# Gate and up projections of 18 feed-forward columns as seven quarter products in place of eight

### What is the reference?

```python
h2 = rms_norm(x, norm_ffn_pre[l])                       # 2048 tokens x 1024, on each core
f = (jax.nn.silu(h2 @ w_ffn_gate[l]) * (h2 @ w_ffn_up[l])) @ w_ffn_down[l]   # D_FF = 2816
x = x + rms_norm(f, norm_ffn_post[l])
```

### Which lines change?

For columns 4 to 21, tokens are taken as two pairs of 512-token blocks (k = 0, 1) and the 8 channel chunks as two halves. Gate and up weights by low and high channels are a 2x2 block matrix, activations by low and high channels and first and second token block are another. Their product is made by seven quarter products (4 matmuls of 128x128 by 128x512 each), with sums and differences of the blocks as operands, in place of eight. VectorE makes the operand sums in bf16: three sums and two in-place differences of 128x2048 for each k, and five of 128x512 for each column. ScalarE copies three intermediate banks to SBUF in f32, VectorE and GpSimd add them up to the four outputs, and silu and products give `hid` as before. The down weights lie in one tile for each column and are loaded in seven parts; the first four token tiles of the down projection begin with columns 0 to 13 over all 8 banks, and then take the rest. Of the diff, the new semaphore names are left out.

```diff
     ring, n[0] = list(range(8)), 0
-    for f, tb in left + [(f, tb) for f in range(4, NF) for tb in range(4)]:
+    for f, tb in left:
         block(f, tb, False)
     return out, tr, ffn, early, n_early, user
+SBLOCKS = [(f, k) for f in range(4, NF) for k in range(2)]
+WD_PARTS = [range(0, 5), range(5, 8), range(8, 11), range(11, 14), range(14, 17), range(17, 20), range(20, 22)]
+WD_FIRST = 14
...
-        hid = [bfv(o, 1024) for o in [A + f * 1024 for f in range(4)] + [A + 16384, A + 17408] +
-               [A + 19456 + f * 1024 for f in range(6)] + [O_OP + f * 1024 for f in range(10)]]
+        hid = [bfv(o, 1024) for o in [A + f * 1024 for f in range(4)] + [A + 16384, A + 17408, A + 18432] +
+               [A + 25600 + f * 1024 for f in range(3)] + [O_OP + f * 1024 for f in range(10)] + [O_C1, O_C1 + 1024]]
         sring = [f32v(O_C1 + 3072 + i * 512, 512) for i in range(4)]
-        Wd = bfv(A + 4096, 11264).rearrange("p (f d) -> p f d", f=NF)
-        xring3 = [f32v(O_HT + i * 1024, 1024) for i in range(4)]
-        tile3 = [f32v(O_HT + 4096 + i * 1024, 1024) for i in range(4)]
+        Hs = [[bfv(A + 4096 + (k * 3 + q) * 1024, 1024).rearrange("p (c t) -> p c t", c=4) for q in range(3)] for k in range(2)]
+        WS = [bfv(A + 19456 + i * 1792, 1792).rearrange("p (c f) -> p c f", c=28) for i in range(3)]
+        tiles = sring + [f32v(A + 10240 + i * 512, 512) for i in range(6)]
+        T1, T2, T3, TU, TZ = (tiles[2 * q:2 * q + 2] for q in range(5))
+        Wd = [bfv(o, 512) for o in [A + 14336 + c * 512 for c in range(4)] + [A + 24832] +
+              [A + 21248 + c * 512 for c in range(3)] + [A + 23040 + c * 512 for c in range(3)] +
+              [A + 4096 + c * 512 for c in range(6)] + [O_HT + c * 1024 for c in range(5)]]
+        xring3 = [f32v(A + 10240 + i * 1024, 1024) for i in range(4)]
+        tile3 = [f32v(o, 1024) for o in (O_C1 + 3072, O_C1 + 4096, A + 7168, A + 8192)]
...
-            pe.wait_ge(landed["wd"], 16 * 11)
+            def product(n, k, w4, rows, first):
+                for c in range(4):
+                    m = e.matmul(bank(k), lhsT=w4[:, c, :], rhs=rows[:, c, :], start=(first and c == 0), stop=False,
+                                 skip_group_check=True)
+                m.then_inc(done["m"], 1)
+            for n, (f, k) in enumerate(SBLOCKS):
+                W = WS[f % 3]
+                lo, hi = h2T[:, 0:4, :], h2T[:, 4:8, :]
+                t1, t2 = tok(2 * k), tok(2 * k + 1)
+                H1, H6, H7 = Hs[k]
+                q = 4 * (n % 2)
+                pe.wait_ge(done["asum"], 5 * (f - 4) + 5)
+                pe.wait_ge(done["bsum"], 5 * k + 5)
+                if n < 2:
+                    for j in range(4):
+                        bank_free(TAIL_USER[q + j])
+                if n >= 2:
+                    pe.wait_ge(done["up"], n - 1)
+                product(n, q, W[:, 16:20, :], H1, True)
+                if n >= 2:
+                    pe.wait_ge(done["hid1"], n - 1)
+                product(n, q + 3, W[:, 20:24, :], lo[:, :, t1], True)
+                if n >= 2:
+                    pe.wait_ge(done["zc"], n - 1)
+                    pe.wait_ge(done["u11"], n - 1)
+                product(n, q + 2, W[:, 0:4, :], lo[:, :, t2], True)
+                if n >= 2:
+                    pe.wait_ge(done["t"], n - 1)
+                product(n, q + 1, W[:, 8:12, :], H6, True)
+                pe.wait_ge(done["m1c"], n + 1)
+                product(n, q, W[:, 4:8, :], H7, False)
+                pe.wait_ge(done["m2c"], n + 1)
+                product(n, q + 3, W[:, 12:16, :], hi[:, :, t1], False)
+                pe.wait_ge(done["m3c"], n + 1)
+                product(n, q + 2, W[:, 24:28, :], hi[:, :, t2], False)
+            def down(i, h, cs):
+                k = (i % 4) * 2 + h
+                for f in cs:
+                    for q, part in enumerate(WD_PARTS):
+                        if f in part:
+                            pe.wait_ge(landed["wd%d" % q], 16 * len(part))
+                    m = e.matmul(bank(k), lhsT=hid[f][:, i * 128:(i + 1) * 128], rhs=Wd[f][:, HF[h]], start=(f == 0),
+                                 stop=(f == NF - 1), skip_group_check=True)
+                return m
+            NS = len(SBLOCKS)
+            pe.wait_ge(done["hid"], NB)
+            pe.wait_ge(done["hid1"], NS)
+            pe.wait_ge(done["zc"], NS)
+            pe.wait_ge(done["hid2"], NS - 1)
+            for f in range(WD_FIRST):
+                for i in range(4):
+                    for h in range(2):
+                        down(i, h, [f])
+            pe.wait_ge(done["hid2"], NS)
             for i in range(NT):
-                pe.wait_ge(done["hid"], NB)
                 for h in range(2):
-                    k = (i % 4) * 2 + h
-                    if i < 4:
-                        bank_free(TAIL_USER[k])
-                    else:
+                    if i >= 4:
                         pe.wait_ge(done["sq3"], 2 * (i - 4) + h + 1)
                         pe.wait_ge(done["t3"], 2 * (i - 4) + h + 1)
-                    for f in range(NF):
-                        m = e.matmul(bank(k), lhsT=hid[f][:, i * 128:(i + 1) * 128], rhs=Wd[:, f, HF[h]], start=(f == 0),
-                                     stop=(f == NF - 1))
-                    m.then_inc(done["down"], 1)
+                    down(i, h, range(WD_FIRST if i < 4 else 0, NF)).then_inc(done["down"], 1)
         @block.scalar
...
+            act.wait_ge(done["hid"], NB)
+            for n, (f, k) in enumerate(SBLOCKS):
+                q, s_ = 4 * (n % 2), n % 2
+                act.wait_ge(done["m"], 7 * n + 1)
+                if n >= 2:
+                    act.wait_ge(done["hid2"], n - 1)
+                e.activation(out=T1[s_], in_=bank(q), func=AF.Copy).then_inc(done["m1c"], 1)
+                act.wait_ge(done["m"], 7 * n + 2)
+                if n >= 2:
+                    act.wait_ge(done["w"], n - 1)
+                e.activation(out=T2[s_], in_=bank(q + 3), func=AF.Copy).then_inc(done["m2c"], 1)
+                act.wait_ge(done["m"], 7 * n + 3)
+                if n >= 2:
+                    act.wait_ge(done["c22"], n - 1)
+                    act.wait_ge(done["up"], n - 1)
+                e.activation(out=T3[s_], in_=bank(q + 2), func=AF.Copy).then_inc(done["m3c"], 1)
+                act.wait_ge(done["m"], 7 * n + 7)
+                if n >= 2:
+                    act.wait_ge(done["hid2"], n - 1)
+                e.activation(out=TZ[s_], in_=bank(q + 2), func=AF.Silu).then_inc(done["zc"], 1)
+                act.wait_ge(done["u11"], n + 1)
+                e.activation(out=TU[s_], in_=TU[s_], func=AF.Silu).then_inc(done["zu"], 1)
...
+            lo, hi = h2T[:, 0:4, :], h2T[:, 4:8, :]
+            def row_sums(k):
+                t1, t2 = tok(2 * k), tok(2 * k + 1)
+                dve.wait_ge(done["h2T"], 8 * k + 8)
+                e.tensor_tensor(out=Hs[k][0], in0=lo[:, :, t1], in1=hi[:, :, t2], op=ALU.add).then_inc(done["bsum"], 1)
+                e.tensor_tensor(out=Hs[k][1], in0=lo[:, :, t1], in1=lo[:, :, t2], op=ALU.add).then_inc(done["bsum"], 1)
+                e.tensor_tensor(out=Hs[k][2], in0=hi[:, :, t1], in1=hi[:, :, t2], op=ALU.add).then_inc(done["bsum"], 1)
+            def row_differences(k):
+                t1, t2 = tok(2 * k), tok(2 * k + 1)
+                dve.wait_ge(done["ffn"], 16 * k + 16)
+                e.tensor_tensor(out=lo[:, :, t2], in0=lo[:, :, t2], in1=hi[:, :, t2], op=ALU.subtract).then_inc(done["bsum"], 1)
+                e.tensor_tensor(out=hi[:, :, t1], in0=hi[:, :, t1], in1=lo[:, :, t1], op=ALU.subtract).then_inc(done["bsum"], 1)
+            def slab_sum(f, j):
+                W = WS[f % 3]
+                dve.wait_ge(landed["ws%d" % (f % 3)], 32 * ((f - 4) // 3 + 1))
+                o, x0, x1, op = ((16, 0, 12, ALU.add), (20, 8, 12, ALU.add), (24, 0, 4, ALU.add), (4, 4, 12, ALU.subtract),
+                                 (8, 8, 0, ALU.subtract))[j]
+                e.tensor_tensor(out=W[:, o:o + 4, :], in0=W[:, x0:x0 + 4, :], in1=W[:, x1:x1 + 4, :],
+                                op=op).then_inc(done["asum"], 1)
+            def up_first(n):
+                f, k = SBLOCKS[n]
+                dve.wait_ge(done["zu"], n + 1)
+                e.tensor_tensor(out=hid[f][:, tok(2 * k)], in0=bank(4 * (n % 2) + 3), in1=TU[n % 2],
+                                op=ALU.mult).then_inc(done["hid1"], 1)
+            dve.wait_ge(done["out"], 2 * NT)
+            row_sums(0)
+            row_differences(0)
+            row_sums(1)
+            for j in range(5):
+                slab_sum(4, j)
             for b in range(N_EARLY, NB):
                 st = FFN[b]
                 dve.wait_ge(done["silu"], b + 1 - N_EARLY)
                 dve.wait_ge(done["ffn"], 2 * b + 2)
-                if st["f"] >= 12:
-                    for s in range(3):
-                        dve.wait_ge(landed["ys%d" % s], 16 * (6 if s == 0 else 5))
```

(78 more changed lines are left out.)

### What did one profiled run look like?

One profiled execution on the slowest core, in us unless ns is written; L12 is line 12 of the kernel. 1 busy time (PEld: TensorE's weight loads), 2 busy tenths in 40 slices (PEclk: granted clock), 3 DMA queues, 4 the chain that ended last, 5 costly groups with the idle time before them and its releaser, 6 DMA issues.

```text
span 1124.0 us, 19319 instructions; the slowest of 8 cores (1121.5 to 1124.0 us)
## 1 busy us (share of the span) xinstructions
PE 1079.6 (96%) x6785; PEld 588.5 (52%) x6896; DVE 517.0 (46%) x808; ACT 476.5 (42%) x904; POOL 96.1 (9%) x133
## 2 busy tenths in 40 slices
PE   3999999999999999999999999999999999999997
PEld 2857464558765795444444444444444444444443
DVE  4753758675467775343347777221111122122222
ACT  4535576667576667222225887211111111222221
POOL 6620000000000000001000000111111000000000
PEclk9999999999999999999999999999999999999999
DMA  8961211220132205616005641654544210233321
GB/s 238 197 96 20 41 18 20 30 38 11 20 58 34 45 3 90 117 19 94 1 1 183 211 150 57 94 78 78 79 77 76 39 27 1 105 121 109 110 100 57
DMA packets 31917, 82.66 MB, mean 74 GB/s; under 512 B 4016, under 2 KB 4272, under 8 KB 31696
## 3 DMA queue, kind: packets, MB, share of 16 engines
q0 software_dynamic: 18768, 36.31, 21.5%
q1 hardware_dynamic: 13056, 45.10, 12.1%
HBM read 100.93 MB, written 16.78 MB: 105 GB/s over the span
## 4 chain that ended last, share of the span: by engine, by line
PE 82%; ACT 6%; issue 4%; DVE 4%; DMA 3%; DVEq 0%; ACTq 0%; SPq 0%
PE ps L710 47%; PE ps L960 13%; PE ps L745 6%; DMA arena<-x 3%; PE ps L814 3%; PE ps L912 2%; PE ps L903 2%; PE ps L757 2%; ACT arena L1082 2%; PE ps L726 2%; PE ps L838 1%; PE ps L843 1%; ACT arena L990 1%; DVE arena L1301 1%; DVE arena L1296 1%
## 5 line engine op out<-in xcount | busy, mean ns | idle before, releaser
L710 PE MATMUL ps<-arena 128*128 128x512 bf16 x2614 | 607.8, 379 | 5.2 <-ACT arena L990 0.9
L710 PEld LDWEIGHTS ps<-arena 128*128 128x128 bf16 x2688 | 260.2, 98 | 291.8 <-issue 4.0
L960 PE MATMUL ps<-arena 128*128 128x512 bf16 x690 | 151.4, 379 | 1.8 <-DVE arena L1326 1.1
L1326 DVE TENSOR_TENSOR arena<-ps,arena 128x512 bf16<-128x512 f32 x76 | 52.6, 692 | 207.2 <-PE ps L710 206.8
L1133 ACT ACTIVATE arena<-ps 128x512 f32<-128x512 f32 x76 | 45.4, 597 | 212.9 <-PE ps L710 212.9
L1008 ACT ACTIVATE arena<-ps 128x512 bf16<-128x512 f32 x160 | 95.3, 596 | 64.1 <-PE ps L814 61.4
L960 PEld LDWEIGHTS ps<-arena 128*128 128x128 bf16 x704 | 68.8, 98 | 84.4 <-issue 1.5
L990 ACT ACTIVATE arena<-ps 64x512 bf16<-64x512 f32 (+1 forms) x134 | 79.5, 593 | 54.7 <-PE ps L726 51.5
L745 PE MATMUL ps<-arena 128*128 128x256 bf16 x768 | 96.5, 278 | 2.1 <-ACT arena L990 1.0
L1175 DVE TENSOR_TENSOR arena<-ps,arena 128x512 bf16<-128x512 f32 x96 | 66.4, 691 | 58.3 <-PE ps L710 55.6
L1193 DVE TENSOR_TENSOR arena<-arena 128x512 bf16<-128x512 bf16 x160 | 65.6, 420 | 52.5 <-ACT arena L1008 51.6
(11 more groups left out here) (87 smaller groups left out, 908.9 us busy)
## 6 DMA issues: line engine op xcount, KB each, us to landing
arena<-x SPq DMA_DIRECT2D x32, 512.0 KB, 5.7
y<-arena SPq DMA_DIRECT2D x31, 512.0 KB, 2.9
arena<-y SPq DMA_DIRECT2D x16, 512.0 KB, 4.3
arena<-w_qk POOLq DMA_DIRECT2D x24, 256.0 KB, 4.4
arena<-w_fg POOLq DMA_DIRECT2D x22, 256.0 KB, 4.2
arena<-w_fu POOLq DMA_DIRECT2D x22, 256.0 KB, 5.9
arena<-w_fd POOLq DMA_DIRECT2D x11, 512.0 KB, 8.2
arena<-w_gt POOLq DMA_DIRECT2D x16, 256.0 KB, 4.0
```

The costliest lines, as they stand in the source:

```text
L710: m = e.matmul(out, lhsT=w_tile[:, c, :], rhs=lhsT[:, c, tok(tb)], start=(c == 0), stop=(c == 7))
L960: m = e.matmul(bank(k), lhsT=hid[f][:, i * 128:(i + 1) * 128], rhs=Wd[:, f, HF[h]], start=(f == 0), stop=(f == NF - 1))
L1326: e.tensor_tensor(out=hid[st["f"]][:, tok(st["tb"])], in0=bank(st["bank"][1]), in1=sring[b % 4], op=ALU.mult).then_inc(done["hid"], 1)
```

### How long did it take before?

| | before |
|---|---|
| time, median of 3 | 1125.08 us |
| time of the profiled execution | 1125.58 us |
| its span, slowest core | 1124.0 us |
| TensorE matmul busy | 1079.6 us (96%), 6785 instructions |
| VectorE busy | 517.0 us (46%) |
| ScalarE busy | 476.5 us (42%) |
| GpSimd busy | 96.1 us (9%), 133 instructions |
| share of the chain that ended last | PE 82%, ACT 6%, issue 4%, DVE 4%, DMA 3% |
| L710 (projections, gate and up among them) | 607.8 us busy, 47% of the chain |
| L960 (down projection) | 151.4 us busy, 13% of the chain |
| L1133 ScalarE silu of a 128x512 bank | 597 ns each |
| L1326 VectorE product of bank and silu | 692 ns each |

### What was expected?

TensorE was taken to bound the feed-forward stage: 1125 - 31 (fewer matmuls) + 3 (entry wait) + 6 (exit wait) = 1103 us, range 1096 to 1115.

### Faster or slower?

The edit cost 3.3% of the run time.

| | before | after |
|---|---|---|
| time, median | 1125.1 us | 1162.6 us (1160.9 to 1163.7, 4 runs) |
| ratio, 95% interval | | 1.0327 [1.0314, 1.0340] |
| profiled execution: its time / span of slowest core | 1125.6 / 1124.0 us | 1163.7 / 1162.1 us |
| TensorE busy | 96% | 91% |
| VectorE busy | 517.0 us | 647.2 us |

A forecast was written before the change was run, and what follows sets the result against it.

The forecast's parts named there:

- The saving on TensorE: Feed-forward columns 4 to 21: 1,008 matmuls in place of 1,152, 217 us in place of 248, 31 us less.
- The step that failed: Columns 4 to 21: VectorE 4.5, ScalarE 3.0, GpSimd 4.1 to 5.7 us stay under 6.03, so TensorE stays dense.
- two bank sets leave slack: Middle of columns 4 to 21: with all engines under 6.03 us a double block, two bank sets keep TensorE dense.
- The prediction's own prices: Per double block: VectorE pass 0.69 us, slab sum 0.42, ScalarE pass 0.60, GpSimd two-input pass 1.2 to 1.7.
- The rival that was named: Columns 4 to 21: GpSimd passes of 2.5 us set 8.0 us a double block; kernel near 1175 us; slower 0.07.
- The edges: Entry and exit of columns 4 to 21: TensorE waits add 3 us and 6 us.
- the entry: Start of columns 4 to 21: VectorE has 13 us of sums and old products, so TensorE waits about 3 us.
- the exit: Before the down projection: eleven weight loads delay GpSimd's subtraction; TensorE waits about 7 us, 6 more than before.
- the down projection, forecast to keep its pace: Down stage after columns 4 to 21: same matmuls, same pace, no time added.

### Why was the prediction wrong?

**The main cause.** The stage is the seven-product part, columns 4 to 21, in 36 double blocks (one column, two token blocks). Each double block closes a chain over three engines: ScalarE's copies, GpSimd's subtraction, VectorE's addition, its slab sums (the sums of weight blocks for the next column), two more VectorE passes, the silu of the first token block on ScalarE, and only then the copies of the next double block, since ScalarE and VectorE take their instructions in the order issued. In every second double block the way leads through TensorE, which waits there for the slab sums, 1.9 us on the mean. One turn takes 7.5 us in the trace, TensorE's 28 matmuls 6.03 us. So the stage took 266 us on core 0, where its matmuls need 217, and 269.7 us on the slowest core, against 248.6 before the change. With the silu issued after the next copies, and nothing else changed, it took 239.4 us and the kernel 1132 us; with the slab sums moved to the head of the double block alone, 219.8 us and 1112 to 1116 us; with both, 217.3 us and 1110 us. With the orders moved the kernel is faster than the 1125 us before the change, so what made it slower is the order in which two engines issue work that they have ample time for.

**The saving on TensorE** was forecast as 31 us (144 matmuls of 0.216 us). The size is right: with the silu and the slab sums both moved the stage is 217.3 us, against 248.6 before the change. In the kernel as changed none of it arrived.

**The step that failed** is the one from sums of busy time to a dense TensorE: for each double block VectorE was to be busy 4.5 us, ScalarE 3.0 and GpSimd 4.1 to 5.7, all under TensorE's 6.03, "and two bank sets leave slack". The sums were nearly right: GpSimd's two-input pass took 1.27 us (its last one 1.49 on the mean), within the 1.2 to 1.7 assumed, and over the stage on the slowest core VectorE was busy 168 us, GpSimd 164 and ScalarE 98, which is 4.7, 4.6 and 2.7 for each double block. But a busy sum gives the period only where the engine can run ahead. Here the first silu hangs on the end of its own double block and stands ahead of the next one's copies, so the second bank set gave the copies nothing. From start to start, the path in the trace is 1.44 us (subtraction) + 0.61 (addition) + 1.57 (three slab sums) + 0.85 + 0.78 (two VectorE passes) + 0.54 (silu) + 1.69 (three copies) = 7.48. The prediction's own prices, added along this path, would have warned: 1.2 to 1.7 for the subtraction, three VectorE passes at 0.69, 2.5 slab sums at 0.42 and four ScalarE passes at 0.60 make 6.7 to 7.2 us, more than 6.03.

**The rival that was named** had the right shape, a stage not paced by TensorE, but the wrong limit: a GpSimd pass of 2.5 us, GpSimd busy all the time, and 1175 us for the kernel. GpSimd's pass took 1.27 us, and between double blocks GpSimd stood idle for 80 us in all, waiting for ScalarE's copies. That 1175 lies near the measured 1163 us is chance.

**A term that was missing** is the mutual hold-up of VectorE and GpSimd. A slab sum was priced at 0.42 us and took 0.70 on the mean in the steady part, because GpSimd's second pass runs at the same time; with that pass cut to 8 of its 512 columns it took 0.417 us, the stage became 21 us shorter and the kernel 25. This agrees with the Trainium skill, "SBUF — State Buffer", section "Who interferes with whom", by which a VectorE instruction with two SBUF inputs contends with a GpSimd instruction that reads SBUF. It cost time only while it lay in the closed chain: with the silu and the slab sums both moved the sums still took 0.65 us each, and TensorE never waited for them in the steady part.

**The edges** were forecast well. At the entry, TensorE's wait for VectorE (the operand sums and the products of the old blocks) before the first quarter product was forecast at 3 us and came to 1.8: VectorE's eight passes of 128x2048 took 1.22 us each as estimated, but one started every 1.13. At the exit, TensorE's wait before the down projection was forecast at about 7 us, 6 more than before; it was 7.7, 6.6 more. The timeline shows the forecast cause, eleven down-weight loads that GpSimd issues ahead of the last subtraction (L1619). The copy that the subtraction needs ended at 991.98, and the subtraction began at 996.18, 4.2 us later; the rest of the wait is the chain of passes behind it. No run tried the exit without these loads. The lines (start us, us, engine, line):

```profile
990.36 5.90 POOL L1608 DMA_DIRECT2D arena<-w_fd  x11
...
996.18 1.37 POOL L1619 TENSOR_TENSOR arena<-arena 128x512 f32<-128x512 f32 x1
...
1000.89 0.69 DVE L1436 TENSOR_TENSOR arena<-ps,arena 128x512 bf16<-128x512 f32 x1 [0.82 <-ACT arena L1222]
```

**Two small terms were not seen.** The weight loads of the first three columns now run beside the loads of the residual's rows. On the slowest core one row came late, TensorE waited 5.5 us for it at 618 us and ran at a granted clock of 0.66 from 620 to 630 us; the early products ended 6.4 us later than before. With these loads issued after the output projection no such delay was left, and the kernel took 1155 us in place of 1162.6. And the down projection, forecast to keep its pace, became 2.2 us longer: after the 7.7 us wait its first matmuls ran at half clock (granted clock 0.50 from 1002.0 to 1006.3 us). Weight loads of the slowest core there, 0.43 us apart where a matmul of 0.216 us is usual:

```profile
1003.28 0.15 PEld L1008 LDWEIGHTS ps<-arena 128*128 128x128 bf16 x1 [0.28 <-issue]
1003.71 0.15 PEld L1008 LDWEIGHTS ps<-arena 128*128 128x128 bf16 x1 [0.27 <-issue]
```

Put together on the slowest core: 1124.0 + 6.4 + 1.8 + 21.1 + 6.6 + 2.2 = 1162.1 us. The forecast of 1103 had only -31 + 3 + 6. Had the stage kept TensorE's pace, the measured terms would give 1124.0 + 6.4 + 1.8 - 31.3 + 6.6 + 2.2 = 1109.7 us; with the silu and the slab sums both moved, the span of the slowest core was 1108.1 to 1109.4 us (times of 1109.6 to 1110.9).

### What carries over to other kernels?

Where work on the bounding engine is traded for passes on others, sum the passes of each engine per period, and then walk the instructions once around in issue order, from an engine's first instruction for block n to its first for block n+1; if a path leads through the results of block n, the period cannot be shorter than its length, gaps between engines included, however many buffers there are. An instruction at the end of a block's dependencies belongs behind the first ones of the next block in its engine's queue, and work with time to spare belongs where its engine waits anyway. Where passes of two engines hold each other up, look first at those in such a chain: here the others cost nothing.

### What was not expected of the hardware?

- A bf16 sum of 128x512 on VectorE took 0.417 us on the mean with GpSimd's second pass cut to 8 columns, and 0.705 us beside the full pass over SBUF, with the same operands. The delay is uneven: half of the 90 sums on the slowest core took at most 0.414 us, and one took 1.49. GpSimd's last pass took 1.27 us in some double blocks and 1.49 on the mean in the kernel as changed.
- After a TensorE wait of 7.7 us the granted clock was 0.5 (1.2 of 2.4 GHz) from 1002.0 to 1006.3 us, at the start of the down projection; over the 40 us from 1000 us on it was 0.92 on the mean on the slowest core:

```profile
1000.00:1040.00 40.00, 37.57 (x162) 16.85 (x167) 6.03 (x10) 5.56 (x14) 0.49 (x1) 0.92 0.52 119
```

  The columns are window, length, busy us (count) of TensorE, its weight loads, VectorE, ScalarE and GpSimd, then the granted clock, the share of the DMA engines and GB/s.
  After waits of 2 us within columns 4 to 21 the same core fell to about half clock for a few microseconds twice (from 740 and from 802 us); core 0 had waits of up to 2.1 us there and kept 1.00.
- Six weight loads (256 KB each as they land, in bf16) beside the rows of the residual moved the start of the next stage by 1.7 to 7 us, unevenly over the cores.
